# Two folded panels computed a group sooner, a PSUM bank taken ahead of four others, VectorE reordered, and a split last sum

**Profile.** One profiled execution on the slowest core, in us unless ns is written; L12 is line 12 of the kernel. 1 busy time (PEld: TensorE's weight loads), 2 busy tenths in 40 slices (PEclk: granted clock), 3 DMA queues, 4 the chain that ended last, 5 costly groups with the idle time before them and its releaser, 6 DMA issues.

```text
span 2702.7 us, 37247 instructions; the slowest of 8 cores (2688.1 to 2702.7 us)
## 1 busy us (share of the span) xinstructions
PE 2626.4 (97%) x12924; PEld 1248.9 (46%) x12924; DVE 1389.5 (51%) x2192; ACT 558.8 (21%) x1060; POOL 149.5 (6%) x273
## 2 busy tenths in 40 slices
PE   6999999989999999999999999999999999999996
PEld 2565545534444444444444444444444444444442
DVE  4644243575455455445544653358555436525546
ACT  4301234321011111111143013441101001101112
POOL 2000000000000000000000000000000000000001
PEclk9999999999999999999999999999999999999998
DMA  9899977744544554454489436215364354445433
GB/s 234 136 148 177 186 172 168 175 94 86 93 87 82 133 98 90 104 115 82 85 183 234 80 74 156 98 48 94 63 109 80 73 94 82 82 75 94 90 71 137
DMA packets 67508, 308.32 MB, mean 114 GB/s; under 512 B 7552, under 2 KB 9728, under 8 KB 45312
## 3 DMA queue, kind: packets, MB, share of 16 engines
q0 software_dynamic: 40976, 243.84, 49.1%
q1 hardware_dynamic: 26352, 62.09, 7.2%
HBM read 494.68 MB, written 26.74 MB: 193 GB/s over the span
## 4 chain that ended last, share of the span: by engine, by line
PE 91%; DMA 5%; DVE 3%; issue 1%; ACT 0%; POOL 0%; DVEq 0%; ACTq 0%; POOLq 0%; SPq 0%
PE ps L838 37%; PE ps L883 22%; PE ps L648 15%; PE ps L779 4%; PE ps L669 4%; PE ps L802 4%; DMA xst<-x 2%; PE ps L599 2%; DMA wsl<-w_v 1%; PE ps L627 1%; PE ps L857 1%; DVE hT L1369 1%; PE ps L615 1%; DVE xT L1160 1%; DMA wsl<-w_u 0%
## 5 line engine op out<-in xcount | busy, mean ns | idle before, releaser
L883 PE MATMUL ps<-ym,wsl 128*128 128x512 bf16 x2816 | 609.6, 379 | 0.0
L883 PEld LDWEIGHTS ps<-ym,wsl 128*128 128x128 bf16 x2816 | 275.5, 98 | 332.7 <-issue 1.1
L1504 DVE TENSOR_TENSOR xT<-ps,xT 128x512 f32<-128x512 f32 x256 | 177.0, 692 | 350.4 <-PE ps L883 350.4
L838 PE MATMUL ps<-hT,wsl 128*128 128x512 bf16 x1344 | 318.7, 380 | 4.1 <-DVE ym L1454 4.1
L838 PE MATMUL ps<-hT,wx 128*128 128x512 bf16 x1344 | 304.3, 380 | 0.0
L838 PE MATMUL ps<-hx,wsl 128*128 128x512 bf16 x1344 | 303.8, 379 | 0.0
L648 PE MATMUL ps<-ym,wsl 128*128 128x512 bf16 x1024 | 224.0, 381 | 5.6 <-DVE xT L1327 5.6
L648 PE MATMUL ps<-hT,wsl 128*128 128x512 bf16 x1024 | 223.4, 379 | 0.0
L838 PEld LDWEIGHTS ps<-hT,wsl 128*128 128x128 bf16 x1344 | 131.5, 98 | 163.7 <-issue 6.1
L1092 ACT ACTIVATE ym<-ps 128x512 f32<-128x512 f32 x84 | 50.2, 597 | 751.5 <-PE ps L838 728.6
L838 PEld LDWEIGHTS ps<-hT,wx 128*128 128x128 bf16 x1344 | 131.6, 98 | 159.3 <-issue 1.3
(11 more groups left out here) (151 smaller groups left out, 2199.5 us busy)
## 6 DMA issues: line engine op xcount, KB each, us to landing
wsl<-w_gate POOLq DMA_DIRECT2D x44, 1024.0 KB, 8.8
wsl<-w_up POOLq DMA_DIRECT2D x44, 1024.0 KB, 9.3
wsl<-w_down POOLq DMA_DIRECT2D x48, 768.0 KB, 7.0
xst<-x SPq DMA_DIRECT2D x128, 256.0 KB, 6.5
wsl<-w_out POOLq DMA_DIRECT2D x16, 1024.0 KB, 12.1
y<-xT SPq DMA_DIRECT2D x32, 512.0 KB, 10.4
xT<-x POOLq DMA_DIRECT2D x16, 512.0 KB, 34.2
wsl<-w_v POOLq DMA_DIRECT2D x8, 1024.0 KB, 15.7
```

The lines of the kernel that those rows point to most:

```text
L838: mm = pe.matmul(ps[:, banks.bank["made", p, name, q, r], :], lhsT=w[:, k, :], rhs=MOVING[m][:, k, :], start=(opens and k == 0), stop=(k = ...
L883: m = pe.matmul(ps[:, b, :], lhsT=w[:, k * PW + cc * 128:k * PW + (cc + 1) * 128], rhs=hid[t][:, k, :], start=(k == 0), stop=(k == nf - 1))
L1504: dve.tensor_tensor(out=xR[:, t, oc, :], in0=psum("dn", p, gi, t, oc), in1=xR[:, t, oc, :], op=ALU.add).then_inc(*dve_out.tick("dn", p, gi ...
```

**Timings so far.**

| what | value |
|---|---|
| time, median of 3 | 2704.91 us |
| the profiled execution, its own time | 2704.27 us |
| its span (slowest core, core 2) | 2702.7 us |
| spans of the 8 cores | 2688.1 to 2702.7 us |
| granted TensorE clock, cores | 0.992 to 0.994 |
| TensorE busy | 2626.4 us (97%) |
| VectorE, ScalarE, GpSimd busy | 1389.5, 558.8, 149.5 us |
| moved by DMA | 308.32 MB, mean 114 GB/s |

**Computes.**

```python
D_MODEL, D_FF, CHUNK, N_MEM = 2048, 5632, 64, 256

def reference(x, ...):                                   # x (4, 4096, 2048), mem (4, 256, 2048)
    h = rmsnorm(x, norm_mix_g)
    proj = h @ w_in                                      # 3072 columns
    y_pool = multiscale_pool(proj[..., :1024], pool_w, pool_scale)   # windows 2, 4, 8, 16
    y_sgu = spatial_gating(proj[..., 1024:], sgu_norm_g, w_spatial, b_spatial)
    x = x + concatenate([y_pool, y_sgu]) @ w_out
    h = rmsnorm(x, norm_xattn_g)
    m = rmsnorm(mem, norm_mem_g)
    # 4 heads of 512: softmax((h w_q)(m w_k)^T / sqrt(512)) (m w_v) w_o
    x = x + memory_cross_attention(h, m, w_q, w_k, w_v, w_o)
    h = rmsnorm(x, norm_ffn_g)
    x = x + (silu(h @ w_gate) * (h @ w_up)) @ w_down
    return rmsnorm(x, final_norm_g)
```

**Modification.** Folds 6 and 7, which make panel "vwo" 3, are computed after the group (1,0) instead of after (1,1). The bank of the sum of squares of tile 1 ahead of the FFN is taken before the first pair's four banks instead of amid them. VectorE makes the sixth product's activations (`mixed(..., 6)`) and the next panel's seventh product's weights after the first panel's `second_fifth` addition, not before it. The last sum of squares is two matmuls, of the first 15 chunks' accumulated squares and of the 16th's; the last 1/rms is also written into its PSUM bank, from which VectorE reads it, while GpSimd reads a copy in SBUF that ScalarE writes after it. GpSimd scales five chunks of the last tile instead of four.

```diff
@@ -22,7 +22,7 @@
 NSLOT = 4
 PW = 256
 
-Y_POOL = 4
+Y_POOL = 5
 HALO = 16
 FF_GROUPS = [(0, 8), (8, 12), (20, 12), (32, 12)]
 LAST = len(FF_GROUPS) - 1
@@ -43,7 +43,7 @@
 
 KV_AFTER = {("a", 0): 2, ("a", 1): 2, ("u", 0): 2, ("a", 2): 2, ("u", 1): 2, ("a", 3): 3, ("u", 2): 3, ("u", 3): 1,
             ("wo", 0): 1, ("wo", 1): 1, ("wo", 2): 1, ("wo", 4): 1, ("sc", 1): 1, ("sc", 2): 1, ("sc", 4): 1,
-            ("sc", 10): 1, ("sc", 11): 1, ("sc", 13): 1, ("sc", 14): 1, ("pv", 0): 2, ("pv", 1): 2}
+            ("sc", 10): 1, ("sc", 11): 1, ("sc", 13): 1, ("sc", 14): 1, ("pv", 0, 1): 2, ("pv", 1, 0): 2}
 
 
 def kv_after(p, *stage):
@@ -129,7 +129,8 @@
             kv(p, "sc", n)
         for i in range(4):
             out.append(("vwo", i))
-            kv(p, "pv", i)
+            for t in range(2):
+                kv(p, "pv", i, t)
         for gi, (f0, nf) in enumerate(FF_GROUPS):
             for i in range(nf // 2):
                 out += [("gate", f0 // 2 + i), ("up", f0 // 2 + i)]
@@ -568,9 +569,10 @@
                     pe.wait_ge(*evicted(before))
                 return b
 
-            def stat(what, p, t):
-
-                b = bank("stat", what, p, t)
+            def stat(what, p, t, b=None):
+
+                if b is None:
+                    b = bank("stat", what, p, t)
                 pe.wait_ge(*sq_added.at(what, p, t, KC - 1))
                 pe.matmul(ps[:, b, :], lhsT=onesf[:], rhs=accumulator(what, p, t), start=True, stop=True
                           ).then_inc(*summed.tick("stat", what, p, t))
@@ -844,6 +846,7 @@
                     if gi == 0:
                         pair = [panel(p, name, 0) for name in ("gate", "up")]
                         outs = [(name, cc) for name in ("gate", "up") for cc in range(2)]
+                        for_sum = bank("stat", "ffn", p, 1)
                         for t in range(2):
                             for k in range(KC):
                                 for name, cc in outs:
@@ -860,7 +863,7 @@
                                     if k == KC - 1:
                                         m.then_inc(*summed.tick(name, p, t, cc))
                                 if (t, k) == (0, 4):
-                                    stat("ffn", p, 1)
+                                    stat("ffn", p, 1, for_sum)
                         for _, j in pair:
                             close(j)
                     for name, q in products_of(gi):
@@ -892,7 +895,12 @@
                                 stat("mix", 1, tt)
                                 stat_tok("mix", 1, tt)
                 if p == NPASS - 1:
-                    stat("fin", p, 1)
+                    b = bank("stat", "fin", p, 1)
+                    pe.wait_ge(*sq_added.at("fin", p, 1, KC - 2))
+                    pe.matmul(ps[:, b, :], lhsT=onesf[:], rhs=sqacc[1], start=True, stop=False)
+                    pe.wait_ge(*squared.at("fin", p, 1, KC - 1))
+                    pe.matmul(ps[:, b, :], lhsT=onesf[:], rhs=sgt[0][:], start=False, stop=True
+                              ).then_inc(*summed.tick("stat", "fin", p, 1))
 
 
         def act_prog(act):
@@ -1071,8 +1079,7 @@
                             nn = tail.index((t, oc))
                             if nn == 2:
                                 rstd_of("ffn", p, 0)
-                    if t == 1:
-                        kv(p, "pv", i)
+                    kv(p, "pv", i, t)
                 rstd_of("ffn", p, 1)
 
                 def silu(dst, src, *key):
@@ -1119,7 +1126,11 @@
                         for nn, (i, t, cc) in enumerate(out_groups(LAST_DOWN[p])):
                             oc = 2 * i + cc
                             act.wait_ge(*dve_out.at("dn", p, gi, t, oc))
-                            square(xR[:, t, oc, :], T, "fin", p, t, oc)
+                            if (p, t, oc) == (1, 1, KC - 1):
+                                act.activation(out=sgt[0][:], in_=xR[:, t, oc, :], func=AF.Square
+                                               ).then_inc(*squared.tick("fin", p, t, oc))
+                            else:
+                                square(xR[:, t, oc, :], T, "fin", p, t, oc)
                             if (p, t) == (1, 1) and oc >= KC - Y_POOL:
 
                                 act.wait_ge(*squared.at("fin", p, t, oc))
@@ -1133,7 +1144,14 @@
                                 act.wait_ge(*xst_land[n % 4].at(n))
                                 to_h("mix", G_MIX, 1, tt, c, xst[n % 4])
                 if p == 1:
-                    rstd_of("fin", 1, 1)
+                    act.wait_ge(*summed.at("stat", "fin", 1, 1))
+                    act.activation(out=rstd[1], in_=psum("stat", "fin", 1, 1), func=AF.Ln, scale=1.0 / D,
+                                   bias=eps[:, 0:1]).then_inc(*act_out.tick("stat", "fin", 1, 1))
+                    act.wait_ge(*act_out.at("stat", "fin", 1, 1))
+                    act.activation(out=psum("stat", "fin", 1, 1), in_=rstd[1], func=AF.Exp, scale=-0.5
+                                   ).then_inc(*rstd_done.tick("in bank"))
+                    act.activation(out=rstd[1], in_=rstd[1], func=AF.Exp, scale=-0.5
+                                   ).then_inc(*rstd_done.tick("fin", 1, 1))
 
 
         def dve_prog(dve):
@@ -1155,10 +1173,12 @@
                 sq_no[0] += 1
 
             def to_y(p, t, c):
+                ends = (p, t) == (1, 1)
                 if c == 0:
-                    dve.wait_ge(*rstd_done.at("fin", p, t))
+                    dve.wait_ge(*(rstd_done.at("in bank") if ends else rstd_done.at("fin", p, t)))
                 dve.scalar_tensor_tensor(out=xR[:, t, c, :], in0=xR[:, t, c, :],
-                                         scalar=gv[:, G_FINAL + c:G_FINAL + c + 1], in1=rstd[t],
+                                         scalar=gv[:, G_FINAL + c:G_FINAL + c + 1],
+                                         in1=psum("stat", "fin", 1, 1) if ends else rstd[t],
                                          op0=ALU.mult, op1=ALU.mult).then_inc(*dve_out.tick("y", p, t, c))
 
             def kv(p, *stage):
@@ -1387,8 +1407,8 @@
                         p_turned(15)
                     if nn > 0:
                         add_square(T, "ffn", p, *order[nn - 1])
-                    if t == 1 and oc % 4 == 3:
-                        kv(p, "pv", oc // 4)
+                    if oc % 4 == 3:
+                        kv(p, "pv", oc // 4, t)
                     if (t, oc) in tail and tail.index((t, oc)) in range(4, len(tail), 2) and early:
                         normalise(0, early.pop(0))
                 add_square(T, "ffn", p, 1, KC - 1)
@@ -1439,7 +1459,6 @@
                 times_gated(1, 0)
                 times_gated(1, 1)
                 mixed(H12, H12, H22, ALU.subtract, 7)
-                mixed(H21, H21, H11, ALU.subtract, 6)
 
                 def products_out(gi, name, q):
 
@@ -1447,12 +1466,15 @@
                     ahead = n + 1 if (name, q) != products_of(gi)[-1] else None
                     y = chain[n % 2]
                     col = 2 * q - FF_GROUPS[gi][0]
-                    if ahead is not None:
+                    if ahead is not None and n > 0:
                         weights(ahead, 7)
                     dve.wait_ge(*summed.at("product", p, name, q, 5))
                     dve.wait_ge(*act_out.at("second", p, name, q))
                     dve.tensor_tensor(out=y, in0=psum("made", p, name, q, 1), in1=y, op=ALU.add
                                       ).then_inc(*dve_out.tick("second_fifth", p, name, q))
+                    if n == 0:
+                        mixed(H21, H21, H11, ALU.subtract, 6)
+                        weights(ahead, 7)
                     if ahead is not None:
                         weights(ahead, 4)
                     if name == "up":
@@ -1521,7 +1543,8 @@
                         if p == 1 and t == 1 and i >= 5:
                             for _ in range(2):
                                 to_y(p, 0, ahead.pop(0))
-                add_square(T, "fin", p, 1, KC - 1)
+                if p == 0:
+                    add_square(T, "fin", p, 1, KC - 1)
                 for c in ahead:
                     to_y(p, 0, c)
                 if p == 1:
```

**Forecast.** TensorE, busy for 97% of the span, was taken as the bound, and after the last matmul the end. Gains of 5 + 7 + 2.5 = 14.5 us from 2704.9 give 2690.4 us; predicted 2690.5 us, 2685 to 2698.

**Outcome.** About level: a run takes 0.45% less time than it did.

The kernel after takes 2694.23 us, the median of ten runs, beside 2705.98 us for the kernel before in as many; the ratio is 0.9955 with a 95% interval of 0.9944 to 0.9965, so 11.8 us or 0.45% less. The profiled execution took 2693.25 us with a span of 2691.7 us, cores from 2676.2 to 2691.7 us. In some runs half of the chip ran at a lower clock: the medians given here are of all runs, the ratios leave those runs out, and where it befell the profiled run (gate and up held back; VectorE's order alone) cores 4 to 7 are read.

What follows compares the result with a forecast made beforehand.

Steps and rivals of the forecast that it cites:

- The FFN's start: Start of the FFN in both passes: waits for the addition and the silu and pass 0's slow clock go, together 7 us.
- the addition that TensorE waited for: FFN's start, L1454: with one `mixed` and the sum behind it, ready before the first product ends; 4.1 us go.
- the slow clock after that wait: FFN's start, pass 0: eight matmuls took 3.09 us where eight elsewhere take 1.89; some 1.5 us go.
- the bank no longer waits for the silu: FFN's start: the bank that waited for ScalarE's first silu no longer does, 1.6 us.
- The folded panel: Panel "vwo" 3, pass 0: folds come 6.9 us earlier, 5 us of TensorE's 8.1 us wait go, slower clock included.
- The end: After the last matmul: earlier sum, VectorE's eleven chunks in 8 to 10 us, five on GpSimd; 2.5 us in all.
- The sum in two parts: The end: the sum's second part waits for a square rather than for its addition, about 0.9 us sooner.
- The other side: Wo panels and fold buffer hold TensorE and VectorE, GpSimd's fifth chunk ends the kernel later: 2708 us; slower given 0.02.

**Why the prediction was right, and where its terms were off.**

The time was forecast as 2690.5 us, in 2685 to 2698 us, and was 2694.2 us: faster, by 11.8 us where 14.5 us were forecast. The cause of the gain is idle time taken from TensorE at three places and from the stores at the end. By stages, medians of the cores: 3.1 us at the folded panel, 6.5 us at the two starts of the FFN, 3.7 us at the end, 13.3 us in all, where 5, 7 and 2.5 us were forecast. That the errors of the terms (1.9 and 0.5 us too much, 1.2 us too little) cancel in part is luck. Each part made alone showed the gain of its own stage (5.0, 6.5 and 3.8 us), and elsewhere only what differs between executions (up to 0.9 us).

**The FFN's start, forecast 7 us, measured 6.5 us.** The steps were: the addition that TensorE waited for (4.1 us) comes before the second big sum of activations; the slow clock after that wait goes; the bank no longer waits for the silu (1.6 us). All three are in the trace. The wait for the addition fell to 0.6 us. After the wait of 2.4 us, eight matmuls had taken 3.09 us on the core shown, for the most part at the lower of TensorE's two clock levels (1.2 GHz), and take 1.89 us after. The slow stretch on that core before, with the granted clock (0.50) third from the end:

```profile
615.60:619.00 3.40, 3.40 (x10) 1.18 (x9) 2.33 (x4) 0.60 (x1) 0.00 (x0) 0.50 1.01 137
```

Half of the cores had that slow stretch before (108.1 us for the stage), half had not (106.4 us), so it is worth 1.7 us on four cores and nothing on the others. The forecast had counted it, as 1.5 us, for every core. The two waits aren't worth their sum in pass 0: the order alone brings 3.4 us there and the bank 0.2 us more, as TensorE then only comes sooner to the addition. The new order did not shift the cost to a later product: both stages are shorter and what follows is the same to 0.1 us.

**The folded panel, forecast 5 us, measured 3.1 us: the term that was too large.** With the folds moved and nothing else the stage gained 5.0 us in its one execution; over three executions with the move and three without, the means are 3.6 us apart. The stage is that from the first matmul of fold 4 to the first of the FFN in pass 0, 65.8 us before and 62.7 us after; in it TensorE waits for panel "vwo" 3, which holds folds 6 and 7. The prediction saw that the load of "vwo" 2 would run beside the last fold's store, but left some 2 us (6.9 - 5) for that and for the buffers' waits together. From the first matmul of fold 4, the last fold's store was issued at 28.8 us on all cores before, and at 21.9 to 24.4 us after: 6.9 us sooner where the Wo panels had landed in time, and up to 2.5 us less where they had not (on two cores TensorE waited 1.9 and 2.3 us for one). Then the store took 4.9 to 7.2 us, where it had taken 2.6 to 3.1 us, as "vwo" 2 was just loading. On the slowest core after, it was issued here,

```profile
532.74 0.32 SPq L436 DMA_DIRECT2D vwo_s<-xst  x1
```

and these are the issues between 532 and 540 us, with their time to landing (the fourth load of x is issued just after):

```profile
wsl<-vwo_s POOLq DMA_DIRECT2D x1, 1024.0 KB, 10.5
xst<-x SPq DMA_DIRECT2D x3, 256.0 KB, 5.2
vwo_s<-xst SPq DMA_DIRECT2D x1, 512.0 KB, 6.1
```

The same on the slowest core before, between 536 and 541 us:

```profile
wsl<-vwo_s POOLq DMA_DIRECT2D x1, 1024.0 KB, 10.6
xst<-x SPq DMA_DIRECT2D x3, 256.0 KB, 5.7
vwo_s<-xst SPq DMA_DIRECT2D x1, 512.0 KB, 2.9
```

The last load itself did not get shorter, 10.5 us beside 10.6, because it shared the DMA engines both times with four loads of x. Over the eight cores its median was 9.5 us. With the four loads of x issued after the panel's landing, it took 6.0 to 7.8 us, median 6.8 us, and the stage another 5.5 us less; with the gate and up loads behind it held back instead, it took 6.8 to 9.5 us, median 8.9 us. The slow clock belongs to the same cost: the granted clock was half for 3.4 to 10.2 us in or just behind the wait for the panel on all eight cores before, for 3.4 or 6.8 us on six after, and on none with the loads of x held. So what held the panel was not the time at which its folds were computed alone, but a chain of transfers, of which the prediction counted one link. On the core that set the time of the profiled execution (another one before than after) this stage gained just 0.4 us (66.1 before, 65.7 us after), which is why the time fell by less than the 13.3 us of the medians. It was one of the two cores that waited for a Wo panel.

The Trainium skill says on the page "DMA: Bandwidth & Descriptors", section "Issuing engines are not separate DMA queues", that transfers started by different engines end up on the same 16 DMA engines and interleave. The runs agree: a panel that GpSimd issued took 9.5 us beside SyncE's loads of x and 6.8 us without them (medians of the cores). In "Queues, rings and completion order" the same page of the Trainium skill says that an engine takes turns among the queue rows that have work. That agrees with the four loads of another issuer (1 MB together) costing the panel 2.7 us, and the two of 1 MB each behind it on its own queue 0.6 us, which is within what executions differ by; no run here shows the turns themselves.

**The end, forecast 2.5 us, measured 3.7 us: the term that was too small.** The prediction took 8 to 10 us for VectorE's eleven chunks and 1.69 us for each of GpSimd's, as before the change. They took 7.3 us and 1.24 us each. It had read VectorE's row as one speed, 1.0 us a chunk, and had not seen that the slowness was mutual. Before, while both engines read only SBUF, they advanced one chunk for one chunk: VectorE's four beside GpSimd's started every 1.67 us (1.75 us each), like GpSimd's own, and the rest every 0.66 us (0.74 us each). The 1.0 us is the mean of the two. With the same code but for VectorE's operand put back in SBUF, the five took 7.95 us, VectorE's eleven some 12.4 us (from 2671.4 to 2683.8), and the end was back at 22.8 us. The operand's place is worth 3.5 of the 3.7 us. The sum in two parts came 1.1 us sooner than the sum in one (3.4 us after the last addition's start, not 4.5), but hardly any of that reaches the end when it is made without the operand in PSUM.

The Trainium skill, page "SBUF — State Buffer", section "Who interferes with whom", says that a VectorE instruction with two inputs in SBUF contends with a GpSimd instruction that reads SBUF, and one with at most one input there does not (outside certain modes). The trace agrees for this instruction: beside GpSimd a chunk every 1.67 us with two inputs in SBUF, and every 0.66 us with one of them in PSUM.

**The other side.** The way to a slower kernel that the prediction named, Wo panels too late and the fold's buffer not free, did occur in part: TensorE waited 1.9 us for a Wo panel on the slowest core, 2.3 us on another, and on a third 0.9 us until VectorE had read a fold out of PSUM. It took back less than the move gave. GpSimd's fifth chunk did not end the kernel later either: on the slowest core it was done 0.7 us before VectorE's last.

**What to carry to other kernels.**

An engine's reads matter as much as its work: where VectorE and GpSimd share a job in float32 from SBUF, a common operand that lies in PSUM for one of them can make both faster. When a load is late, look at what else was issued within a microsecond of it by any engine, and when that is needed; here, to issue four loads that nobody needs soon a little later was worth 5.5 us, more than moving the work. The mean of a row that ran partly beside another engine hides two speeds: look at its shortest and its longest instruction. Order the vector engine's queue by who waits first, and add up two waits on the same path only after asking whether the second merely takes over from the first.

**What the runs showed of the hardware.**

- At the end the stores keep the 16 DMA engines at 0.99 to 1.02 and 367 to 396 GB/s once VectorE reads from PSUM. From SBUF they stood at 0.49 for 8 us.
- Beside GpSimd's operation on float32 in SBUF, VectorE's with two inputs in SBUF took 1.75 us a chunk of 128x512, 0.74 us without GpSimd, and 0.74 us beside it with one input in PSUM. GpSimd's own started every 1.67 us in the first case and every 1.23 us in the last.
- TensorE's granted clock went to half after some waits and not after others of the same length: after 2.41 us, the eight matmuls took 2.5 to 3.1 us on four cores (108.1 us stages) and 1.89 us on four (106.4 us stages). In the executions with the folds moved alone and with the end alone it was five and three of the eight cores.
- A store of 512 KB (the last fold's) took 2.6 to 3.1 us before the change, 4.9 to 7.2 us beside a load of 1 MB after it, and 9.1 to 14.6 us (the stores of folds 4 and 5) beside two loads of Wo panels.
